# Four squares more on GpSimd, and a context unit moved into the next phase's first pair

## The chip, the cores and the metric

One core of one Trainium2 chip. The metric is the device time of one launch in microseconds (us), as the median of the runs. TensorE (PE in the profile) does the matrix products, VectorE is DVE, ScalarE is ACT, GpSimd is POOL, SyncE is SP. PEld is the weight load of TensorE.

## The reference, cut to what matters

A two-layer backbone over 512 latent and 256 context tokens of width 1024. Each layer has a half-step SwiGLU feed-forward part, a token mixer and a second feed-forward part; each begins with a modulated RMSNorm of the stream that the part before has just updated:

```
def rmsnorm(x, w):
    y = xf * lax.rsqrt(jnp.mean(xf * xf, axis=-1, keepdims=True) + EPS)
def modulate(x, w, shift, scale):
    return rmsnorm(x, w) * (1 + scale) + shift
x   = x   + 0.5 * g1  * swiglu(modulate(x,   nw[0], sh1, sc1), ffn1_up[l], ffn1_down[l])
ctx = ctx + 0.5 * cg1 * swiglu(modulate(ctx, nw[0], ch1, cs1), ffn1_up[l], ffn1_down[l])
```

## The kernel before

The stream `x` lies in SBUF with the 1024 channels on partitions, as DC = 8 chunks of 128 channels, and 768 tokens along the free dimension (512 latent, then 256 context). Products keep fp32 accuracy with three terms: weights are split into `whi` and `wlo`, activations into `hhi` and `hlo` (or `mhi`, `mlo`), and hi·hi, hi·lo and lo·hi are added. A *unit* is one 128-channel output of a phase, two units are a *pair*. ACT makes the high part of a unit's weights (`split_hi`), DVE the low part (`split_lo`).

A list `plan` of phases (`up`, `down`, `proj`, `gates`, `out`) sets the order of work, and each engine has its own instruction order written out by hand, tied to the others by counting semaphores. Five phases end before a norm that another phase needs: the last third of `down` three times and `out` twice. Each of these five ends with a *tail*: its last four units, 0 to 3, are computed first for one part of the tokens and then for the other. For four tails (called tails 1 to 4 here, in order of time) the parts are the 512 latent and the 256 context tokens (`BOTH`), for tail 5 they are the two halves of 256 latent tokens (`LATENT_HALVES`). Tails 1, 3 and 4 have units of 6 chunks (18 products a part), tails 2 and 5 units of 8 chunks (24 products a part). Tails 1 and 4 go before `proj`, the others before `up`.

In a tail, TensorE's order before the change is: units 0 to 3 of the first part; unit 0 of the second part; the first norm sum; unit 1; `norm_spread` of the first part (transposes that put 1/rms of the tokens into PSUM); units 2 and 3. Then comes the next phase's `first_pair` (line 1313): it waits for the low weights of both its units (`lo_split`), and then takes chunk after chunk of the first part's new activations, for both units at once: four products with `hhi`, then two with `hlo`. Between its chunks 1 and 2 stands the second norm sum, and before chunk 4 (before chunk 7 in tail 5) the second `norm_spread`. Then come the chunks 8 to 15, those of the second part.

A norm sum (line 1343) adds the squares of a token over all channels. ACT makes the squares (`square_ahead`, line 1578), POOL adds those of chunks 0 to 5 into `ssq` (line 2045), and TensorE multiplies `ssq` and the two last squares by a column of ones, three products of one column for each 128 tokens. A fp32 product shows as two records in the trace.

The new activations of chunk i: DVE scales `x` by 1/rms (`scaled`, line 1826), ACT adds the shift and rounds (`hhi`, line 1617). For an even chunk DVE makes `hlo` (`rest`, line 1836), for an odd one ACT makes the shifted value once more (line 1620) and POOL subtracts (`odd_chunks`, line 2057). On DVE the order around the first spread is `norm_chunk(0)`, `split_lo` of the second unit of the next phase, `norm_chunk(1)`, which scales chunk 1 and then makes `hlo` of chunk 0:

```
dve.wait_ge(bc_ready, ph["norm"] + 1)
norm_chunk(ph, 0)
split_lo(*second_unit(nxt))
norm_chunk(ph, 1)
```

`update_ahead` on DVE (line 1870) adds a finished unit to `x`. In an `up` phase with modulation jobs SP's queue waits with `load_mod` for the tail's last unit (`w_used`), with the weights of the third and fourth unit queued behind it.

Of the kernel before, what the change touches and what calls it, by code (L numbers as in the profile page):

```python
# [191 lines left out]
def build(nc, t):  # L192
# [289 lines left out]
    for ph_ in plan:  # L482
        if last_norm_out(ph_):
            ph_.update(norm=norm, sq=sq_count, used=used_count, split=split)
            two = ph_["ahead"] is not None
            norm, split = norm + 1 + two, split + two
            sq_count, used_count = sq_count + (DC + DC // 2 if two else DC), used_count + (DC if two else SQ_ADDED)
    LAST_NORM = plan[-1]["norm"]

    def cond_of(part):  # L490
# [662 lines left out]
    with ctx:  # L1153
# [110 lines left out]
        def _(pe):  # L1264
# [81 lines left out]
                mm.then_inc(var_ready, 1)  # L1346

            def norm_sum_ahead(ph, half):
                norm_sum((ph["ahead"][half],), ph["used"] + SQ_ADDED + 2 * half, ph["sq"] + DC + half * DC // 2)

            def norm_spread(n, parts, jobs):

# [70 lines left out]
            first_sums(0)  # L1423
            pe.wait_ge(xt_used, NBLK)

            def second_half(n_ph):


                if n_ph == 0:
                    return first_inside  # L1430

                def inside(n_pt, k):
                    before = plan[n_ph - 1]
                    if before["ahead"]:
                        if (n_pt, k) == (0, 2):
                            norm_sum_ahead(before, 1)
                        if (n_pt, k) == (0, 4 if before["ahead"] is BOTH else DC - 1):
                            if before["ahead"] is LATENT_HALVES:
                                a = 3 * plan[n_ph]["layer"] + 2 * plan[n_ph]["ffn"]
                                pe.wait_ge(ht_ready, h_base(a) + DC)  # L1440
                            norm_spread(before["norm"] + 1, before["ahead"][1:], jobs_before(before))
                return inside
# [25 lines left out]
            def tail(ph, kk):  # L1468
                for s in range(DC // 2):
                    products_ahead(ph, s, ph["ahead"][0], kk)  # L1470
                products_ahead(ph, 0, ph["ahead"][1], kk)
                norm_sum_ahead(ph, 0)
                products_ahead(ph, 1, ph["ahead"][1], kk)
                norm_spread(ph["norm"], ph["ahead"][:1], jobs_before(ph))
                products_ahead(ph, 2, ph["ahead"][1], kk)
                products_ahead(ph, 3, ph["ahead"][1], kk)

            for n_ph, ph in enumerate(plan):
                l, kind, u0, p0, j0 = ph["layer"], ph["kind"], ph["unit"], ph["pair"], ph["job"]
# [65 lines left out]
        def _(act):  # L1545
# [22 lines left out]
            def square_ahead(ph, s, half):  # L1568


                t0, c = ph["ahead"][half]
                j = DC // 2 + s
                if half and s % 2:
                    act.wait_ge(pair_free, ph["pair"] + 3 + s // 2)
                else:
                    act.wait_ge(ahead_x, 6 * ph["split"] + half * DC // 2 + s // (1 + half) + 1)
                act.wait_ge(sq_used, ph["used"] + (j - 1 if s < 2 or half == 0 else j + 1))
                nc.scalar.activation(sq[:, s % 2, t0:t0 + c], x[:, j * NT + t0:j * NT + t0 + c],  # L1578
                                     ACT.Square).then_inc(sq_ready, 1)

            def tail(ph):
# [14 lines left out]
                norm_chunk(ph, 1)  # L1596
                square_ahead(ph, 2, 1)
                norm_chunk(ph, 2)
                square_ahead(ph, 3, 1)
                norm_chunk(ph, 3)  # L1600
                root(ph["norm"] + 1, ph["ahead"][1:])
                for i in range(4, 2 * DC):
                    norm_chunk(ph, i)

            def root(n, parts):
# [16 lines left out]
            def norm_chunk(ph, i):  # L1622
                nxt, which = following(ph)
                hi_chunk(i, 3 * nxt["layer"] + which, nxt["layer"], which, norm_parts(nxt),
                         h_row)
# [108 lines left out]
        def _(dve):  # L1734
# [140 lines left out]
            def tail(ph):  # L1875
# [16 lines left out]
                norm_chunk(ph, 2)  # L1892
                update_ahead(ph, 2, 1)
                norm_chunk(ph, 3)
                update_ahead(ph, 3, 1)
                norm_chunk(ph, 4)
                norm_chunk(ph, 5)
                reciprocals(ph["norm"] + 1, ph["ahead"][1:])
                norm_chunk(ph, 6)
                norm_chunk(ph, 7)  # L1900
                dve.wait_ge(bc_ready, ph["norm"] + 2)
                for i in range(DC, 2 * DC):
                    norm_chunk(ph, i)
# [133 lines left out]
        def _(pool):  # L2037
# [7 lines left out]
                nc.gpsimd.tensor_tensor(ssq[:, t0:t0 + c], ssq[:, t0:t0 + c], sq[:, j % 2, t0:t0 + c],  # L2045
                                        ALU.add).then_inc(sq_used, 1)

            def odd_chunks(a, parts):


                for i in range(1, 2 * DC, 2):
                    e, j = chunk_at(a, i)
                    t0, m = parts[e]
                    col = slice(j * NT + t0, j * NT + t0 + m)
# [83 lines left out]
            for ph in plan:  # L2138
# [24 lines left out]
                elif last_norm_out(ph):  # L2163
# [3 lines left out]

                    for j in range(DC // 2 if ph["ahead"] else SQ_ADDED):
                        add_squares(j, phase_parts(ph), ph["sq"] + j + 1, ph["used"] + j + 1)
                    for half in range(2 if ph["ahead"] else 0):  # L2170
                        for s in range(2):
                            add_squares(DC // 2 + s, (ph["ahead"][half],), ph["sq"] + DC // 2 * (1 + half) + s + 1,
                                        ph["used"] + DC // 2 + 2 * half + s + 1)
                    if ph["ahead"]:
                        nxt, which = following(ph)
                        odd_chunks(3 * nxt["layer"] + which, norm_parts(nxt))

# [39 lines left out]
```

## Time and profile before

| | |
|---|---|
| median of 3 runs | 2982.85 us (2982.1 to 2983.05) |
| profiled execution | 2981.54 us, of which the span is 2979.3 us |
| busy share of the span | PE 99%, PEld 84%, DVE 52%, ACT 28%, POOL 8% |
| granted TensorE clock, mean | 0.996 |
| chain that ended last | PE 94%, DVE 2%, ACT 2%, issue 1% |

The span is what the trace covers; the time of the profiled execution is 2.2 us more. In the rows a timeline line is: start in us, duration in us, engine, line, operation, output and inputs with their shapes, count; in brackets the idle time before it and what ended it. Records of one engine overlap, so a step is read from start to start.

### The profile page before, as it was taken

To read this page: it belongs to the slowest core of one execution; us is meant where nothing else is said; L and a number is where in the kernel's file an instruction comes from. 1 tells how busy PE (TensorE), PEld (TensorE's weight loads), DVE (VectorE), ACT (ScalarE), POOL (GpSimd) and SP (SyncE) were. 2 spreads that over 40 slices of the span, in tenths; PEclk is the share of its full clock that TensorE was granted. 3 is DMA by queue.
4 is the path that set the end of the run, shared out by engine and by line. 5 is a ranking of instruction groups with operands and counts; after the bars stand their busy time and mean duration, and the time that the engine had idled before them with its cause. 6 is when DMAs were issued, how large, how long until landed. Compare 5 with 4: busy or idle time off the path is not lost.

```text
span 2979.3 us, 41799 instructions
## 1 busy us (share of the span) xinstructions
PE 2935.7 (99%) x16424; PEld 2507.0 (84%) x16424; DVE 1544.0 (52%) x2553; ACT 827.9 (28%) x1145; POOL 250.6 (8%) x253
## 2 busy tenths in 40 slices
PE   7999999999999999999999999999999999999998
PEld 6888888888888888888888888888888778888886
DVE  4676776556343357777765752222245644433333
ACT  4211212243332242112112421121234343422223
POOL 1000000113500020000001100000021500200001
PEclk9999999999999999999999999999999999999998
DMA  8344335121112224344342432222113123333331
GB/s 253 113 120 128 99 113 161 53 65 43 40 46 63 74 78 141 115 133 120 113 142 64 121 91 64 64 62 66 51 43 86 40 71 99 88 102 92 99 90 65
DMA packets 455682, 273.65 MB, mean 92 GB/s; under 512 B 9818, under 2 KB 453892, under 8 KB 455556
## 3 DMA queue, kind: packets, MB, share of 16 engines
q1 hardware_dynamic: 453348, 267.90, 31.5%
q10 hardware_dynamic: 2208, 4.00, 0.4%
q8 instruction: 88, 1.44, 0.2%
q14 instruction: 38, 0.31, 0.0%
HBM read 269.77 MB, written 2.10 MB: 91 GB/s over the span
## 4 chain that ended last, share of the span: by engine, by line
PE 94%; DVE 2%; ACT 2%; issue 1%; DMA 0%; SPq 0%; POOL 0%; DVEq 0%; ACTq 0%; POOLq 0%
PE ps L1274 55%; PE ps L1281 28%; PE ps L1459 3%; PE ps L1313 2%; PE ps L1464 1%; PE ps L720 1%; PE ps L1343 1%; PE ps L700 1%; PE ps L689 1%; DMA wraw<-in_ffn_up 0%; PE ps L602 0%; ACT hhi L1617 0%; ACT whi L1553 0%; DVE x L2001 0%; PE ps L727 0%
## 5 line engine op out<-in xcount | busy, mean ns | idle before, releaser
L1274 PE MATMUL ps<-hhi,whi 128*128 128x512 f32 x3136 | 889.2, 351 | 1.0 <-ACT whi L1553 1.0
L1274 PE MATMUL ps<-hlo,whi 128*128 128x512 f32 x3136 | 879.7, 348 | 0.0
L1740 DVE TENSOR_TENSOR wlo<-wraw,whi 128x1024 fp32r<-128x1024 f32 x371 | 457.5, 1233 | 600.7 <-ACT whi L1553 597.8
L1553 ACT ACTIVATE whi<-wraw 128x1024 fp32r<-128x1024 f32 x371 | 391.5, 1056 | 920.5 <-PE ps L1281 883.9
L1281 PE MATMUL ps<-hhi,wlo 128*128 128x512 f32 x3136 | 627.9, 349 | 0.0
L1274 PEld LDWEIGHTS ps<-hhi,whi 128*128 128x128 f32 x3136 | 500.5, 188 | 86.2 <-issue 6.2
L1281 PEld LDWEIGHTS ps<-hhi,wlo 128*128 128x128 f32 x3136 | 499.6, 188 | 82.1 <-issue 3.2
L1274 PEld LDWEIGHTS ps<-hlo,whi 128*128 128x128 f32 x3136 | 500.4, 188 | 79.7 <-issue 0.5
L1754 DVE SCALAR_TENSOR_TENSOR macc<-modraw,cond,macc 128x256 f32<-128x256 f32 x896 | 366.4, 479 | 0.1
L1274 PE MATMUL ps<-mhi,whi 128*128 128x512 f32 (+1 forms) x1184 | 333.9, 349 | 4.2 <-DVE mlo L1991 3.0
L1274 PE MATMUL ps<-mlo,whi 128*128 128x512 f32 (+1 forms) x1184 | 332.3, 348 | 0.0
L1987 DVE TENSOR_TENSOR mtmp<-ps,stmp 128x512 f32<-128x512 f32 (+1 forms) x154 | 82.7, 573 | 303.0 <-ACT stmp L1691 303.0
L1281 PE MATMUL ps<-mhi,wlo 128*128 128x512 f32 (+1 forms) x1184 | 234.5, 348 | 0.0
L1691 ACT ACTIVATE stmp<-ps 128x512 f32<-128x512 f32 (+1 forms) x154 | 70.7, 504 | 555.1 <-PE ps L1281 555.1
L1274 PEld LDWEIGHTS ps<-mhi,whi 128*128 128x128 f32 x1184 | 188.9, 188 | 37.3 <-DVE mlo L1991 5.1
L1281 PEld LDWEIGHTS ps<-mhi,wlo 128*128 128x128 f32 x1184 | 189.0, 188 | 30.6
L1274 PEld LDWEIGHTS ps<-mlo,whi 128*128 128x128 f32 x1184 | 189.0, 188 | 30.2
L2135 POOL MEMSET ssq<- 128x768 f32 x6 | 4.4, 740 | 2225.8 <-PE ps L1281 1854.6
L2001 DVE SCALAR_TENSOR_TENSOR x<-ps,gate,x 128x512 f32<-128x512 f32 (+3 forms) x156 | 89.9, 635 | 147.5 <-PE ps L1281 147.5
L1991 DVE TENSOR_TENSOR mlo<-mtmp,mhi 128x768 f32 (+3 forms) x88 | 78.5, 892 | 91.1 <-ACT mhi L1695 91.1
L1695 ACT ACTIVATE mhi<-mtmp 128x768 f32 (+3 forms) x88 | 69.8, 793 | 108.2 <-DVE mtmp L1987 108.2
L2045 POOL TENSOR_TENSOR ssq<-ssq,sq 128x512 f32<-128x512 f32 (+2 forms) x46 | 73.4, 1595 | 142.8 <-ACT sq L1578 76.0
(193 smaller groups left out, 2256.2 us busy)
## 6 DMA issues: line engine op xcount, KB each, us to landing
wraw<-in_ffn_up SPq DMA_DIRECT2D x176, 512.0 KB, 3.9
modraw<-in_w_mod SPq DMA_DIRECT2D x64, 1024.0 KB, 5.2
wraw<-in_ffn_down SPq DMA_DIRECT2D x64, 512.0 KB, 4.1
wraw<-in_w_in SPq DMA_DIRECT2D x64, 512.0 KB, 4.0
wraw<-in_ffn_down SPq DMA_DIRECT2D x32, 384.0 KB, 3.3
first_mod<-in_w_mod SPq DMA_DIRECT2D x8, 1024.0 KB, 11.9
wraw<-in_w_out SPq DMA_DIRECT2D x16, 512.0 KB, 3.8
wraw<-in_w_br_pool SPq DMA_DIRECT2D x16, 256.0 KB, 2.7
```

Source lines behind the costliest of these rows:

```text
L1274: nc.tensor.matmul(o, whi[:, slot, k, :], a[:, k * NT + t0:k * NT + t0 + n], start=(k == 0 and a is hi), stop=False)
L1281: mm = nc.tensor.matmul(o, wlo[:, slot, k, :], hi[:, k * NT + t0:k * NT + t0 + n], start=False, stop=k == kk - 1)
L1459: nc.tensor.matmul(o, hi[:, slot, k, :], a[:, k * NT + t0:k * NT + t0 + n], start=(k == 0 and a is mhi), stop=False)
L1553: nc.scalar.activation(whi[:, slot2], wraw[:, slot4], ACT.Copy).then_inc(hi_split, 1)
L1691: ins = nc.scalar.activation(stmp[:, h, pt[0]:pt[0] + pt[1]], pair_ps(buf, 0, pt), ACT.Silu)
L1695: nc.scalar.activation(mhi[:, ds((2 * i + h) * NT, c)], mtmp[:, h, 0:c], ACT.Copy).then_inc(mhi_done, 1)
L1740: nc.vector.tensor_tensor(wlo[:, slot2], wraw[:, slot4], whi[:, slot2].bitcast(F32), ALU.subtract).then_inc(lo_split, 1)
L1754: ins = nc.vector.scalar_tensor_tensor(out=macc[:, buf, c, :], in0=modraw[:, buf, k, :], scalar=cond[:, c * DC + k:c * DC + k + 1], in1=ma ...
L1987: ins = nc.vector.tensor_tensor(mtmp[:, h, pt[0]:pt[0] + pt[1]], pair_ps(buf, 1, pt), stmp[:, h, pt[0]:pt[0] + pt[1]], ALU.mult)
L1991: nc.vector.tensor_tensor(mlo[:, ds((2 * i + h) * NT, c)], mtmp[:, h, 0:c], mhi[:, ds((2 * i + h) * NT, c)].bitcast(F32), ALU.subtract).th ...
L2001: ins = nc.vector.scalar_tensor_tensor(out=x[:, ds(n * NT + t0, m)], in0=pair_ps(buf, s, (t0, m)), scalar=gate[:, ds(e * DC + n, 1)], in1= ...
L2045: nc.gpsimd.tensor_tensor(ssq[:, t0:t0 + c], ssq[:, t0:t0 + c], sq[:, j % 2, t0:t0 + c], ALU.add).then_inc(sq_used, 1)
```

## The change

For every tail: POOL adds all eight squares of each part, so that TensorE's sum is one product for each 128 tokens; unit 1 of the second part goes before the first sum and unit 2 before the first spread; unit 3 of the second part goes between chunks 1 and 2 of the next `first_pair`; the second sum moves from before chunk 2 to before chunk 5, the second spread to before chunk 7 in all five tails. ACT, DVE and POOL get matching orders, and the count of `sq_used` grows by 4 for each tail.

```
@@ plan counts
-            sq_count, used_count = sq_count + (DC + DC // 2 if two else DC), used_count + (DC if two else SQ_ADDED)
+            sq_count, used_count = sq_count + (DC + DC // 2 if two else DC), used_count + (DC + DC // 2 if two else SQ_ADDED)
@@ TensorE
             def norm_sum_ahead(ph, half):
-                norm_sum((ph["ahead"][half],), ph["used"] + SQ_ADDED + 2 * half, ph["sq"] + DC + half * DC // 2)
+                blocks_in = part_blocks(ph["ahead"][half])
+                pe.wait_ge(sq_used, ph["used"] + DC + half * DC // 2)
+                for b in blocks_in:
+                    mm = nc.tensor.matmul(bank(7, 256 + b, 1), ssq[:, b * P:(b + 1) * P], ones[:, 0:1],
+                                          start=True, stop=True)
+                mm.then_inc(var_ready, 1)
...
+            def ahead_chunks(ph):
+                return THIRDS[ph["third"]][1] if ph["kind"] == "down" else DC
...
                         if (n_pt, k) == (0, 2):
+                            products_ahead(before, 3, before["ahead"][1], ahead_chunks(before))
+                        if (n_pt, k) == (0, 5):
                             norm_sum_ahead(before, 1)
-                        if (n_pt, k) == (0, 4 if before["ahead"] is BOTH else DC - 1):
+                        if (n_pt, k) == (0, DC - 1):
...
                 products_ahead(ph, 0, ph["ahead"][1], kk)
+                products_ahead(ph, 1, ph["ahead"][1], kk)
                 norm_sum_ahead(ph, 0)
-                products_ahead(ph, 1, ph["ahead"][1], kk)
+                products_ahead(ph, 2, ph["ahead"][1], kk)
                 norm_spread(ph["norm"], ph["ahead"][:1], jobs_before(ph))
-                products_ahead(ph, 2, ph["ahead"][1], kk)
-                products_ahead(ph, 3, ph["ahead"][1], kk)
@@ ScalarE
-                act.wait_ge(sq_used, ph["used"] + (j - 1 if s < 2 or half == 0 else j + 1))
+                act.wait_ge(sq_used, ph["used"] + (j - 1 if s < 2 or half == 0 else j + 3))
...
                 norm_chunk(ph, 2)
+                norm_chunk(ph, 3)
+                norm_chunk(ph, 4)
                 square_ahead(ph, 3, 1)
-                norm_chunk(ph, 3)
+                norm_chunk(ph, 5)
+                norm_chunk(ph, 6)
                 root(ph["norm"] + 1, ph["ahead"][1:])
-                for i in range(4, 2 * DC):
+                for i in range(7, 2 * DC):
@@ VectorE
                 norm_chunk(ph, 3)
+                norm_chunk(ph, 4)
                 update_ahead(ph, 3, 1)
-                norm_chunk(ph, 4)
                 norm_chunk(ph, 5)
-                reciprocals(ph["norm"] + 1, ph["ahead"][1:])
                 norm_chunk(ph, 6)
                 norm_chunk(ph, 7)
+                reciprocals(ph["norm"] + 1, ph["ahead"][1:])
                 dve.wait_ge(bc_ready, ph["norm"] + 2)
@@ GpSimd
-            def odd_chunks(a, parts):
-                for i in range(1, 2 * DC, 2):
+            def odd_chunks(a, parts, chunks=range(1, 2 * DC, 2)):
+                for i in chunks:
...
-                    for half in range(2 if ph["ahead"] else 0):
-                        for s in range(2):
-                            add_squares(DC // 2 + s, (ph["ahead"][half],), ph["sq"] + DC // 2 * (1 + half) + s + 1,
-                                        ph["used"] + DC // 2 + 2 * half + s + 1)
...
+                        for s in range(DC // 2):
+                            add_ahead(s, 0)
+                        add_ahead(0, 1)
+                        add_ahead(1, 1)
+                        odd_chunks(a, norm_parts(nxt), (1,))
+                        add_ahead(2, 1)
+                        odd_chunks(a, norm_parts(nxt), (3,))
+                        add_ahead(3, 1)
+                        odd_chunks(a, norm_parts(nxt), range(5, 2 * DC, 2))
```

## Rows read from the trace of the kernel before

**Rows 1.** The page: busy time, and the chain that ended last.

```profile
PE 2935.7 (99%) x16424; PEld 2507.0 (84%) x16424; DVE 1544.0 (52%) x2553; ACT 827.9 (28%) x1145; POOL 250.6 (8%) x253
PE 94%; DVE 2%; ACT 2%; issue 1%; DMA 0%; SPq 0%; POOL 0%; DVEq 0%; ACTq 0%; POOLq 0%
```

**Rows 2.** Timeline of PE, tail 1.

```profile
595.73 0.95 PE L1343 MATMUL ps<-ones,ssq 128*128 128x1 f32 x8
596.53 1.93 PE L1343 MATMUL ps<-ones,sq 128*128 128x1 f32 x16
598.32 0.36 PE L1459 MATMUL ps<-mhi,whi 128*128 128x256 f32 x1
...
600.53 0.60 PE L1357 MATMUL ps<-ident,tok 128*128 128x128 f32 x4
...
605.27 0.39 PE L1313 MATMUL ps<-hhi,whi 128*128 128x512 f32 x1
...
608.02 0.50 PE L1343 MATMUL ps<-ones,ssq 128*128 128x1 f32 x4
608.38 1.21 PE L1343 MATMUL ps<-ones,sq 128*128 128x1 f32 x8
609.46 0.48 PE L1313 MATMUL ps<-hhi,whi 128*128 128x512 f32 x1
...
612.38 0.40 PE L1357 MATMUL ps<-ident,tok 128*128 128x128 f32 x2
...
623.91 0.59 PE L1274 MATMUL ps<-hhi,whi 128*128 128x512 f32 x2
```

**Rows 3.** Timeline of DVE, tail 1, around the first spread.

```profile
601.16 0.75 DVE L1826 SCALAR_TENSOR_TENSOR htmp<-x,amul,ps 128x512 f32<-128x512 f32 x1
602.64 1.23 DVE L1740 TENSOR_TENSOR wlo<-wraw,whi 128x1024 fp32r<-128x1024 f32 x1 [0.73 <-ACT whi L1553]
603.78 0.74 DVE L1826 SCALAR_TENSOR_TENSOR mtmp<-x,amul,ps 128x512 f32<-128x512 f32 x1
604.44 0.75 DVE L1836 SCALAR_TENSOR_TENSOR hlo<-htmp,modv,hhi 128x512 fp32r<-128x512 f32 x1
```

**Rows 4.** Timelines of ACT and POOL, tail 1: last square of the first part, a POOL addition, chunk 1.

```profile
594.59 0.63 ACT L1578 ACTIVATE sq<-x 128x512 f32<-128x512 f32 x1 [3.44 <-DVE x L1870]
590.37 1.29 POOL L2045 TENSOR_TENSOR ssq<-ssq,sq 128x512 f32<-128x512 f32 x1 [2.50 <-ACT sq L1578]
606.04 1.31 POOL L2057 TENSOR_TENSOR hlo<-mtmp,hhi 128x512 fp32r<-128x512 f32 x1 [3.56 <-ACT mtmp L1620]
```

**Rows 5.** Timeline of PE, tail 5, from its first spread to its first pair's end.

```profile
2581.87 0.38 PE L1357 MATMUL ps<-ident,tok 128*128 128x128 f32 x2
...
2590.45 0.36 PE L1313 MATMUL ps<-hhi,whi 128*128 128x256 f32 x1
...
2594.07 0.38 PE L1357 MATMUL ps<-ident,tok 128*128 128x128 f32 x2
...
2603.30 0.47 PE L1274 MATMUL ps<-hhi,whi 128*128 128x512 f32 x1
```

**Rows 6.** Timeline of PE, tail 2.

```profile
1089.29 0.60 PE L1357 MATMUL ps<-ident,tok 128*128 128x128 f32 x4
1095.47 0.39 PE L1313 MATMUL ps<-hhi,whi 128*128 128x512 f32 x1
1099.47 0.48 PE L1313 MATMUL ps<-hhi,whi 128*128 128x512 f32 x1
1113.76 0.60 PE L1274 MATMUL ps<-hhi,whi 128*128 128x512 f32 x2
```

**Rows 7.** Timeline of PE, the second unit of the phase behind tail 3.

```profile
1688.53 0.62 PE L1274 MATMUL ps<-hhi,whi 128*128 128x512 f32 x2 [0.48 <-ACT whi L1553]
```

**Rows 8.** Busy time in a stretch of tail 4 (stretch, its length, PE, PEld, DVE, ACT, POOL, granted clock, DMA share, GB/s), and PE's first products.

```profile
2223.00:2225.00 2.00, 2.00 (x12) 2.00 (x11) 0.50 (x2) 0.35 (x2) 0.00 (x0) 0.50 0.00 0
25.53 0.77 PE L1313 MATMUL ps<-hhi,whi 128*128 128x512 f32 x1 [3.82 <-DVE wlo L1740]
```

More of the change, by code:

```diff
@@ L2169, in _, with add_ahead @@
                         add_squares(j, phase_parts(ph), ph["sq"] + j + 1, ph["used"] + j + 1)
-                    for half in range(2 if ph["ahead"] else 0):
-                        for s in range(2):
-                            add_squares(DC // 2 + s, (ph["ahead"][half],), ph["sq"] + DC // 2 * (1 + half) + s + 1,
-                                        ph["used"] + DC // 2 + 2 * half + s + 1)
                     if ph["ahead"]:
                         nxt, which = following(ph)
-                        odd_chunks(3 * nxt["layer"] + which, norm_parts(nxt))
+                        a = 3 * nxt["layer"] + which
+                        def add_ahead(s, half):
+                            n = DC // 2 * (1 + half) + s + 1
+                            add_squares(DC // 2 + s, (ph["ahead"][half],), ph["sq"] + n, ph["used"] + n)
+                        for s in range(DC // 2):
[7 more added lines that the diff above has]
+                        odd_chunks(a, norm_parts(nxt), range(5, 2 * DC, 2))
 _INS = ["x", "c", "ctx", "c_ctx", "w_mod", "b_mod", "norm_w", "ffn1_up", "ffn1_down", "w_in", "w_af_up", "b_af",
```

## The prediction

> **What bounds the kernel.** I read the busy totals and the chain that ended last first: TensorE is busy 99% of the span and the chain runs through it for 94% [rows 1]. So work taken from TensorE is worth its own time, and any new gap on it costs its own time. The change touches only the five tails and what follows them, so I then read the timelines of the engines in each tail. In tail 1 TensorE has no gap from 595.73 to 623.91 [rows 2]: sum, unit 1, spread, units 2 and 3, first pair. The reader is to see how it keeps going: after the first spread at 600.53 two context units, 4.39 us of products up to 605.27, cover the making of chunk 0 and of the low weights that the first pair needs.
>
> **What is removed.** The first sum loses its 16 records on the squares, 596.53 to 598.32: 1.79 us. The second loses 8, 608.38 to 609.46: 1.08 us, some 0.2 of it a wait [rows 2]. In tail 5 both sums are for two blocks each, so they lose 8 records each, about 0.9 apiece. If nothing else moved: 4 x 2.7 + 0.4 (the wait in tails 1 and 3) + 1.8 = about 13 us.
>
> **What POOL gets.** Four additions more in a tail, two of each part. An addition of 512 columns takes 1.29 us and starts 0.7 after its square starts. The last square of the first part starts at 594.59 [rows 4], so its addition would end near 594.59 + 0.71 + 1.29 = 596.6. The new sum stands behind unit 1, at 595.73 + 2.2 = 597.9. It doesn't wait: unit 1 hides the addition with 1.3 us to spare; without this cover it would cost up to 0.9. In the second part an addition is shorter, and the sum that needs it stands three chunks (4.1 us) behind unit 3. Cost of these edits: nothing.
>
> **The first spread and what follows it.** A context unit of a 6-chunk tail takes (605.27 - 600.53 - 0.35 for the four transposes) / 2 = 2.20 us [rows 2]. Unit 2 now goes ahead of the spread, and the sum is 1.79 shorter: the spread moves from 600.53 to 600.53 - 1.79 + 2.20 = 600.94, and TensorE stands at the first pair at 601.29, not at 605.27. Nothing is left to cover what it needs there. DVE began chunk 0 0.63 us after the spread's start (601.16 against 600.53), hence now at 601.57. Its order is chunk 0, low weights of the second unit, chunk 1, `hlo` of chunk 0. From [rows 3]: 0.66 from one scaling to the next instruction (603.78 to 604.44), 1.14 from the low weights to the scaling (602.64 to 603.78). So the low weights start at 602.23 and end 1.23 later, at 603.46. Their high part is no limit: it waits for unit 1, which is done earlier than before, and I get it by 601.3. TensorE starts at 603.5: **a gap of 2.2 us**.
>
> One chunk of 512 columns takes (608.02 - 605.27) / 2 = 1.375 us [rows 2], two thirds of it with `hhi`, 0.92. `hhi` of chunk 0 is used up at 604.4. Chunk 1's scaling starts at 603.37, `hlo` of chunk 0 at 604.03 and ends at 604.78: **a gap of 0.4**, and chunk 0 ends at 605.3. The odd chunk's path over ACT and POOL took from 603.78 [rows 3] to 606.04 + 1.31 = 607.35 [rows 4], 3.57 us; from 603.37 that is 606.94 and with the semaphore 607.0. TensorE wants it at 605.3 + 0.92 = 606.2: **a gap of 0.8**. Chunk 1 ends at 607.45, and unit 3 of the context brings chunk 2 to 607.45 + 2.20 = 609.65. Before it began at 609.46 [rows 2]. So all that the two sums gave, and more, has gone into gaps of 3.4 us. The other chunks of the first part come in time: unit 3 is their cover.
>
> **The second spread.** It now stands before chunk 7. From 609.65: chunks 2 to 4 take 4.12, the short sum 0.4, chunks 5 and 6 2.75, so the spread is at 616.9, against 612.38 [rows 2]. Chunks 8 to 15 can only be scaled behind it. What this costs needs no model: tail 5 of the kernel before has its spread at this very place, with the same 256-column chunks behind it. There the first pair ends at 2603.30, 9.23 us after the spread at 2594.07 [rows 5]. For tail 1: 616.9 + 9.23 = 626.15, against 623.91: **2.24 us later**. Without the lateness TensorE would need 0.2 + 1.375 + the 5.8 of the eight chunks, 7.4 us; so 1.85 of it is gap.
>
> **Sum over the tails.** Tails 3 and 4 have the shapes of tail 1: 2.24 each. Tail 2 has units of (1095.47 - 1089.29 - 0.35) / 2 = 2.92. Its spread goes to 1089.29 - 1.79 + 2.92 = 1090.42, chunk 1 ends 6.51 behind that (607.45 - 600.94), unit 3 at 1099.85 (before 1099.47), the second spread at 1107.1, the end at 1116.35 against 1113.76 [rows 6]: 2.6. The phase behind tails 2 and 3 gives DVE modulation jobs before it lets ACT split the next unit; behind tail 3 TensorE already waits 0.48 for that split [rows 7]. DVE now ends its chunks about 3.3 us later in tail 2, so I put the same half microsecond there and no change behind tail 3. SP's modulation load waits for unit 3 and is issued some 4.3 us later in tails 2 and 3, with two weight loads behind it, but DVE reaches the jobs as much later, so it is hidden; uncovered, one load would cost some us, and the range keeps it. Tail 5: units of 2.9 us and chunks of 0.69. Its spread goes from 2581.87 to about 2583.9, the same three gaps come to 3.0, chunk 2 starts at 2591.4 against 2590.45, the second spread at 2595.3 against 2594.07, and the rest is unchanged [rows 5]: 1.2. Sum: 3 x 2.24 + 2.6 + 0.5 + 1.2 = **11.0 us slower**.
>
> **The clock.** In tail 4 TensorE was granted 0.50 (its lower level, 1.2 GHz) between 2223 and 2225 with no gap, behind the sum of one-column products; behind the 3.82 us gap at the kernel's start a 512-column product took 0.77 instead of 0.39 [rows 8]. Tail 4 lasts 1.2 us longer than tail 1 for it. A tail now has a shorter sum but a gap of 2.2 us, so I leave the number of such stretches at one in five: 0.
>
> The Trainium skill ("TensorE: Matmul & The Clock Gate", section "Why this matters for your kernels") advises against idle gaps between bursts of products, since the clock falls to half behind them. By it the new gaps could each bring a slow stretch; that is a rival below.
>
> **Rivals.**
> (a) The gaps don't appear, the sums' time is won: 2982.85 - 13 = 2970. Needs chunk 0 and the low weights within 0.35 us of the spread, where DVE alone needs 2.5. A weaker form decides the sign: if the gaps behind both spreads (5.3 us a tail) were under half of that, the 2.7 saved would win. For it speaks only that I put the times together from rows of another order. 0.04.
> (b) The second spread's lateness is hidden by something that I don't see and only the first gaps count: 0.6 x 4 + 1.3 = some 3 to 4 us slower in all, 2986. Against it stands tail 5's own row. 0.07.
> (c) The clock falls in most tails. A stretch at half clock costs up to 1.2 us as in tail 4, but overlaps with gaps: 3 to 5 more us, 2997 to 2999. 0.2.
> (d) The modulation load or the jobs behind tails 2 and 3 delay TensorE by some us more: 2997. 0.06.
> Forecast as summed: 0.63.
>
> **The numbers.** The sum was made in one profiled execution of 2981.54 us, a span of 2979.3; the median is 2982.85, so 11.0 gives 2993.9. Its own bounds: gaps between the bare ones and those plus queueing, about 2.5 us down and 3 up. With (c) and (d) above and part of (b) below: 2988 to 3000. A difference of 0.2% (6 us) is about what a measurement of this kernel tells from none: slower than 2988.8 has (c), (d) and nearly all of the forecast, 0.87; within 0.2% 0.09; faster 0.04.
>
> **What would show it.** In the trace after: sums of 8 and 4 records and none on `sq`; behind each first spread a gap of about 2.2 us before the first pair, released by DVE's `wlo`, then 0.4 by DVE's `hlo` and 0.8 by POOL's; behind the second spread four small gaps and an end 9.2 us after it; in tail 1 the next phase starting 2.2 us later by its distance from the tail's start. Wrong would be the prediction if the first pair starts right behind the spread, or if the part behind the second spread takes near 7.4 us.

## The result, and the profile after

Median of six runs 2993.55 us (2990.71 to 2995.29), against 2982.9 us (2979.61 to 2983.53) for six runs of the kernel before beside them: ratio 1.0036, interval 1.0026 to 1.0047. The kernel became 10.7 us slower; 11.0 were forecast. The profiled execution took 2990.71 us, the shortest of the six; its span is 2988.9 us.

The page of the kernel after, busy time and chain, and, from the view of waits, the two of TensorE's that grew (us in total, times, longest):

```profile
PE 2929.6 (98%) x16312; PEld 2495.1 (83%) x16312; DVE 1543.7 (52%) x2553; ACT 829.3 (28%) x1145; POOL 268.9 (9%) x273
PE 93%; DVE 3%; ACT 2%; issue 1%; DMA 0%; POOL 0%; SPq 0%; DVEq 0%; ACTq 0%; POOLq 0%
...
PE ps L1313 <- DVE wlo L1754: 13.7, 6, 3.8
PE ps L1313 <- POOL hlo L2071: 6.1, 17, 0.5
```

TensorE is busy 6.1 us less than before, with 112 records less, and the span is 9.6 us longer [rows 1]. POOL is busy 18 us more. The first pair (line 1313) now waits for low weights six times: once at the kernel's start, as before [rows 8], and once in each tail, 9.9 us in all.

The timeline of PE in tail 1 of the kernel after, from the gap at which each tail can be laid over the same one of another kernel (0.80, for `whi` of one of its units; before it stands at 581.22):

```profile
580.66 0.47 PE L1471 MATMUL ps<-mhi,whi 128*128 128x512 f32 x1 [0.80 <-ACT whi L1577]
...
597.29 0.95 PE L1354 MATMUL ps<-ones,ssq 128*128 128x1 f32 x8
598.10 0.36 PE L1471 MATMUL ps<-mhi,whi_more 128*128 128x256 f32 x1
...
600.33 0.60 PE L1364 MATMUL ps<-ident,tok 128*128 128x128 f32 x4
602.95 0.47 PE L1313 MATMUL ps<-hhi,whi 128*128 128x512 f32 x1 [2.02 <-DVE wlo L1754]
...
604.22 0.74 PE L1313 MATMUL ps<-hlo,whi 128*128 128x512 f32 x2
...
606.36 0.74 PE L1313 MATMUL ps<-hlo,whi 128*128 128x512 f32 x2 [0.48 <-POOL hlo L2071]
606.93 0.28 PE L1471 MATMUL ps<-mhi,whi_more 128*128 128x256 f32 x1
...
609.08 0.39 PE L1313 MATMUL ps<-hhi,whi 128*128 128x512 f32 x1
...
613.20 0.50 PE L1354 MATMUL ps<-ones,ssq 128*128 128x1 f32 x4
...
616.41 0.39 PE L1364 MATMUL ps<-ident,tok 128*128 128x128 f32 x2
...
619.59 0.51 PE L1313 MATMUL ps<-hlo,whi 128*128 128x256 f32 x2 [0.19 <-POOL hlo L2071]
622.49 0.39 PE L1313 MATMUL ps<-hlo,whi 128*128 128x256 f32 x1 [0.37 <-POOL hlo L2071]
623.95 0.39 PE L1313 MATMUL ps<-hlo,whi 128*128 128x256 f32 x1 [0.47 <-POOL hlo L2071]
...
625.64 0.58 PE L1274 MATMUL ps<-hhi,whi 128*128 128x512 f32 x2
```

Against [rows 2] the short sums are there: 8 records, then the next unit 0.81 later. Behind the spread TensorE stands still where two units stood before. Unit 3 follows at 606.93, and the second spread comes 16.08 us after the first, where it was 11.85. The three gaps behind it end when POOL delivers a low part. The tail is 44.98 us long (580.66 to 625.64), against 42.69.

DVE in the same stretch of the kernel after:

```profile
600.96 0.75 DVE L1840 SCALAR_TENSOR_TENSOR htmp<-x,amul,ps 128x512 f32<-128x512 f32 x1 [1.85 <-PE ps L1364]
601.63 1.22 DVE L1754 TENSOR_TENSOR wlo<-wraw,whi 128x1024 fp32r<-128x1024 f32 x1
602.76 0.74 DVE L1840 SCALAR_TENSOR_TENSOR mtmp<-x,amul,ps 128x512 f32<-128x512 f32 x1
603.42 0.75 DVE L1850 SCALAR_TENSOR_TENSOR hlo<-htmp,modv,hhi 128x512 fp32r<-128x512 f32 x1
...
605.13 0.74 DVE L1840 SCALAR_TENSOR_TENSOR mtmp<-x,amul,ps 128x512 f32<-128x512 f32 x1
...
606.32 1.23 DVE L1850 SCALAR_TENSOR_TENSOR hlo<-htmp,modv,hhi 128x512 fp32r<-128x512 f32 x1 [0.44 <-ACT hhi L1631]
...
616.83 0.48 DVE L1840 SCALAR_TENSOR_TENSOR htmp<-x,amul,ps 128x256 f32<-128x256 f32 x1 [2.64 <-PE ps L1364]
```

The first four are in the order of [rows 3], and the low weights, 601.63 to 602.85, are what the first pair waits for. The last row is chunk 8: DVE had been idle for 2.64 us, waiting for the second spread. It is the row to read the end from: the next phase's second pair starts 8.81 us after it (625.64 - 616.83). Before, chunk 8 was scaled at 614.34, and the end came 9.57 after it with TensorE never idle.

POOL in tail 1 of the kernel after, the last addition that the first sum needs and two operations beside chunk 2:

```profile
594.74 1.30 POOL L2059 TENSOR_TENSOR ssq<-ssq,sq 128x512 f32<-128x512 f32 x1 [2.21 <-ACT sq L1589]
...
605.02 1.28 POOL L2071 TENSOR_TENSOR hlo<-mtmp,hhi 128x512 fp32r<-128x512 f32 x1 [4.49 <-ACT mtmp L1634]
606.26 0.73 POOL L2059 TENSOR_TENSOR ssq<-ssq,sq 128x256 f32<-128x256 f32 x1
```

The addition ends at 596.04, 1.25 us before the sum.

### The profile page after: what moved, and what is told of

Read it like the earlier page. It is cut to its first block, busy times and chain, and to the rows that moved or that the text cites. A ratio compares the mean times of both kernels' runs of the same rounds, so it can differ in the third digit from the quotient of the medians.

```text
span 2988.9 us, 41615 instructions
## 1 busy us (share of the span) xinstructions
PE 2929.6 (98%) x16312; PEld 2495.1 (83%) x16312; DVE 1543.7 (52%) x2553; ACT 829.3 (28%) x1145; POOL 268.9 (9%) x273
## 4 chain that ended last, share of the span: by engine, by line
PE 93%; DVE 3%; ACT 2%; issue 1%; DMA 0%; POOL 0%; SPq 0%; DVEq 0%; ACTq 0%; POOLq 0%
PE ps L1274 55%; PE ps L1281 28%; PE ps L1471 3%; PE ps L1313 2%; PE ps L1476 1%; PE ps L720 1%; PE ps L700 1%; PE ps L689 1%; DVE htmp L1840 1%; ACT hhi L1631 0%; DMA wraw<-in_ffn_up 0%; DVE macc L1768 0%; PE ps L602 0%; ACT whi L1564 0%; DVE x L2015 0%
## 5 line engine op out<-in xcount | busy, mean ns | idle before, releaser
L2059 POOL TENSOR_TENSOR ssq<-ssq,sq 128x512 f32<-128x512 f32 (+2 forms) x66 | 92.6, 1403 | 135.1 <-ACT sq L1589 67.0
```

## The experiments

My theory going in was that TensorE waits where unit 3 and unit 2 used to cover it, and the second spread comes so late that chunk 8 sets the end; GpSimd's additions cost nothing. The rivals: the additions, the place of the second spread alone, or the clock. Each kernel was timed in alternation with the kernel before on the same chip. A tail's length in the traces tells more than the median, and the table gives it for four tails, from the gap named above (0.80 us, in tail 5 some 0.9) to the first product of the next phase's second pair (tail 2 has no such gap). Medians are in us.

| kernel | median (before beside it) | ratio, interval | length of tails 1, 3, 4, 5 |
|---|---|---|---|
| before | 2982.9 | | 42.69, 42.69, 43.88, 36.88 |
| after | 2993.55 (2982.9) | 1.0036, 1.0026 to 1.0047 | 44.98, 45.56, 45.57, 39.19 |
| after, again | 2993.15 (2980.77) | 1.0039, 1.0025 to 1.0053 | 45.38, 45.42, 45.39, 39.11 |
| unit 3 back | 2978.54 (2979.99) | 0.9992, 0.9983 to 1.0001 | 42.83, 42.83, 42.84, 36.48 |
| spread early | 2993.48 (2979.99) | 1.0039, 1.0025 to 1.0052 | 44.02, 44.02, 44.63, 41.62 |
| both | 2980.4 (2979.99) | 0.9996, 0.9987 to 1.0005 | 42.85, 42.85, 42.84, 37.74 |
| order of before | 2981.26 (2979.99) | 1.0000, 0.9991 to 1.0009 | 43.56, 43.58, 43.54, 37.00 |
| sums three times | 3012.53 (2980.77) | 1.0104, 1.0089 to 1.0120 | 51.77, 49.62, 49.94, 40.01 |
| gap filled | 2991.78 (2980.77) | 1.0032, 1.0021 to 1.0043 | 44.97, 44.98, 44.99, 38.24 |
| unit 3 back, spread before 6 | 2974.92 (2980.77) | 0.9981, 0.9972 to 0.9990 | 41.48, 41.46, 41.45, 36.05 |
| low weights first | 2989.4 (2981.43) | 1.0025, 1.0015 to 1.0035 | 45.81, 45.77, 45.68, 37.27 |
| unit 3 back, spread before 6, low weights first | 2974.47 (2981.43) | 0.9975, 0.9966 to 0.9984 | 41.17, 41.20, 41.18, 35.35 |

**Unit 3 back.** The changed kernel with one step undone on TensorE:

```
@@ first_pair
-                        if (n_pt, k) == (0, 2):
-                            products_ahead(before, 3, before["ahead"][1], ahead_chunks(before))
@@ tail, behind the first spread
                 norm_spread(ph["norm"], ph["ahead"][:1], jobs_before(ph))
+                products_ahead(ph, 3, ph["ahead"][1], kk)
```

> The changed kernel with one thing put back: unit 3 of the second part stands between the first spread and the first pair again, and not between chunks 1 and 2. Short sums, all additions on GpSimd and the late second spread stay. My theory (nothing covers chunk 0 and the low weights behind the first spread): the gap before the first pair, 2.02 us in each of tails 1 to 4 and 1.76 in tail 5, goes to zero, the gaps for the low parts of chunks 0 and 1 (0.4 and 0.8) stay and so do those behind the second spread: 2993.6 - 9.8 = 2983.7 us, within 1.5, about the kernel before. Rival 1 (the loss comes from GpSimd's four additions more in each tail, through VectorE instructions that take 1.2 us instead of 0.75 while GpSimd works): all additions stay, so at most 1 us is won, 2992 to 2994. Rival 2 (the loss is the half clock in tails 3, 4 and 5): some 2 us are won, 2991 to 2992.

Timeline of PE in tail 1 of this kernel:

```profile
600.54 0.60 PE L1364 MATMUL ps<-ident,tok 128*128 128x128 f32 x4
...
603.16 0.47 PE L1313 MATMUL ps<-hhi,whi 128*128 128x512 f32 x1
...
614.48 0.38 PE L1364 MATMUL ps<-ident,tok 128*128 128x128 f32 x2
...
623.70 0.58 PE L1274 MATMUL ps<-hhi,whi 128*128 128x512 f32 x2
```

The first pair starts 2.62 us behind the spread, exactly as in the changed kernel, but a unit of work stands in between and the gap is gone. The tail is 2.15 us shorter, and the whole loss is gone with it: the ratio's interval holds 1. I had expected 9.8 us back and the ratios say 13. Tail 1, the one without a half-clock stretch, gives 2.15; the gap itself was 2.02, and the 0.3 for chunk 0's low part went too. Tails 3 to 5 give 2.7 each, since their half-clock stretches went as well. All of GpSimd's additions are still in, so they are not what the changed kernel loses. The short sums alone are no gain either as long as the second spread stands at chunk 7: it comes 13.94 us behind the first, and the three POOL gaps behind it stay.

**Spread early.** For tails 1 to 4 the second sum before chunk 4 and the second spread before chunk 5, with ACT's root behind chunk 4 and DVE's reciprocals before chunk 6:

```
-                        if (n_pt, k) == (0, 5):
+                        if (n_pt, k) == (0, 4):
...
-                        if (n_pt, k) == (0, DC - 1):
+                        if (n_pt, k) == (0, 5 if before["ahead"] is BOTH else DC - 1):
```

> The changed kernel with only the second sum and the second spread moved to before chunks 4 and 5 in tails 1 to 4 (tail 5 keeps its spread before chunk 7, its sum goes before chunk 4 too), with ScalarE's root and VectorE's reciprocal moved to match. My theory (1.85 us of gaps behind a spread that stands before chunk 7): the four gaps behind the second spread go in tails 1 to 4, 4 x 1.85 = 7.4 us are won: 2986.2 us, within 1.5; the 2.0 us gap before each first pair stays. Rival 1 (GpSimd's additions): nothing is won, 2993 to 2994. Rival 3 (the root between chunks 4 and 5 holds ScalarE up and makes chunk 5 or 6 late): part of the gain is lost, 2988 to 2991, and a gap stands before chunk 5 or 6.

ACT in tail 1 of this kernel, then DVE, then PE:

```profile
613.12 0.26 ACT L1620 ACTIVATE tok<-ps,eps 128x2 f32<-128x2 f32 x1 [2.15 <-PE ps L1354]
...
613.41 0.17 DVE L1801 RECIPROCAL tok<-tok 128x2 f32<-128x2 f32 x1 [1.08 <-ACT tok L1620]
...
616.51 0.47 DVE L1838 SCALAR_TENSOR_TENSOR htmp<-x,amul,ps 128x256 f32<-128x256 f32 x1
...
614.42 0.39 PE L1364 MATMUL ps<-ident,tok 128*128 128x128 f32 x2
```

I had expected 7.4 us back; none came, and a large part of what stood in the way is the expectation's rival 3. The spread moved two chunks, but tail 1 won only 0.96 us (44.98 to 44.02). ACT reaches the root before TensorE has the sum, and stands 2.15 us in front of chunk 5's `hhi`; DVE stands 1.08 at the reciprocals with the scalings of chunks 6 and 7 queued behind. DVE has no idle time in front of chunk 8 any more: chunk 8, at 616.51, is limited by DVE's own queue and not by the spread at 614.42. The end is 8.92 behind chunk 8 here too. In tail 5, where the new order met the halves of 256 tokens, 2.4 us were lost. The median moved by nothing: the wins in tails 1 to 4 (about 4 us), tail 5's loss, and a stretch of half clock in the middle of the kernel (granted 0.62 from 806 to 815, where the changed kernel has 1.00) about cancel. From the end of tail 1 to tail 2's first spread this trace takes 3.06 us more than the changed kernel's.

**Both.** The two edits together.

> Both edits of the two other kernels together. If the two gaps are separate causes, as I say, they add: 2993.6 - 9.8 - 7.4 = 2976.4 us, within 2, which is faster than the kernel before by 0.2%: the short sums' 12.9 us less the gaps of 1.2 us in each tail that are left. If one gap only hides the other, the time stays above 2981.

Not faster than unit 3 back alone, where 2976.4 us was expected. The second sum, PE in tail 1, and the POOL addition that it waits for:

```profile
612.94 0.61 PE L1354 MATMUL ps<-ones,ssq 128*128 128x1 f32 x4 [0.71 <-POOL ssq L2056]
...
611.74 1.15 POOL L2056 TENSOR_TENSOR ssq<-ssq,sq 128x256 f32<-128x256 f32 x1 [0.40 <-ACT sq L1588]
```

Once the sum stands before chunk 4, TensorE waits 0.71 us for POOL's last addition. POOL itself had been idle for 0.40 us: it waits for the square of unit 3, which ACT makes only at 611.26, behind chunk 4's `hhi`. Chunk 8 is scaled 2.10 us behind the second spread, as in the experiment before (2.09), with DVE busy up to it; counted from the tail's start that is no earlier than with unit 3 back alone (33.93 against 34.03), so the earlier spread is worth nothing here.

**Order of before.** TensorE's order of the kernel before, with the short sums and all additions on POOL; the second sum before chunk 4 and the second spread before chunk 5, the other engines' orders to match:

```
+                norm_sum_ahead(ph, 0)
                 products_ahead(ph, 1, ph["ahead"][1], kk)
-                norm_sum_ahead(ph, 0)
-                products_ahead(ph, 2, ph["ahead"][1], kk)
                 norm_spread(ph["norm"], ph["ahead"][:1], jobs_before(ph))
+                products_ahead(ph, 2, ph["ahead"][1], kk)
+                products_ahead(ph, 3, ph["ahead"][1], kk)
```

> TensorE's order of the kernel before (unit 0, first sum, unit 1, first spread, units 2 and 3, first pair), with the changed kernel's short sums and all additions on GpSimd; second sum before chunk 4, second spread before chunk 5 in tails 1 to 4. The first sum now waits for GpSimd's last addition by about 0.9 us in tails 1, 3 and 4, 0.25 in tail 2, not in tail 5. My theory: all three gaps at the first pair and those behind the second spread are gone in tails 1 to 4, and what is won is 1.79 - 0.9 + 1.0 = 1.9 in tails 1, 3 and 4, 2.4 in tail 2, 1.8 in tail 5: 2982.9 - 9.9 = 2973 us, within 1.5. Rival 1 (GpSimd's additions are what costs): it stays at 2983 or above.

PE in tail 1 of this kernel, then ACT and POOL:

```profile
596.24 1.05 PE L1354 MATMUL ps<-ones,ssq 128*128 128x1 f32 x8 [0.75 <-POOL ssq L2056]
...
608.94 0.50 PE L1313 MATMUL ps<-hhi,whi 128*128 128x512 f32 x1 [0.54 <-ACT hhi L1628]
...
610.97 0.74 PE L1313 MATMUL ps<-hlo,whi 128*128 128x512 f32 x2 [0.83 <-POOL hlo L2068]
...
607.86 0.42 ACT L1588 ACTIVATE sq<-x 128x256 f32<-128x256 f32 x1 [1.71 <-DVE x L1881]
...
609.64 1.27 POOL L2068 TENSOR_TENSOR hlo<-mtmp,hhi 128x512 fp32r<-128x512 f32 x1 [0.56 <-ACT mtmp L1631]
```

My expectation missed by 8 us, and by its time alone this kernel is what rival 1 foretold; only the trace tells them apart. It is the case in which the additions do cost something: without unit 1 as cover the first sum waits 0.75 us, near the 0.9 that the prediction put on that missing cover. The other two gaps are chunk 3's, and the additions are not their cause: POOL was idle for 0.56 us before chunk 3's `hlo`. In this order ACT makes the square of unit 3 before chunk 3 and stands 1.71 us for DVE's update of that unit, so that chunk 3, scaled at 604.99, gets its `hhi` only at 608.18. So moving unit 1 ahead of the sum was needed for the additions to be free; moving unit 2 ahead of the spread and unit 3 behind it was not.

**Changed again, and its sums three times.** The changed kernel once more beside the next ones, and a version in which each tail sum is computed three times over:

```
+                for again in range(3):
                     for b in blocks_in:
```

> The changed kernel itself, again, as the reference of this group on its chip. My theory and all rivals: the same 11 us over the kernel before as in the first measurement (ratio 1.0036), within 2.

> The changed kernel with each of TensorE's tail sums issued three times over (the same one-column products of the added squares, written to the same place), so that TensorE again has as many one-column records as in the kernel before, at the new places; the output is not touched. If the short sums are worth their own time where they stand (my theory): 16 records more before the first spread, 8 more before the second in tails 1 to 4, 8 and 8 in tail 5, at 0.112 each: 4 x 2.7 + 1.8 = 12.6 us slower than the changed kernel, 3003 to 3007 on the scale of 2993.6. If the production of chunks on VectorE, ScalarE and GpSimd is what bounds the tails, so that TensorE's sums are hidden in gaps: at most 4 us slower, since the second sums' 0.9 us would vanish in the gaps and only part of the first sums' would show.

PE's first sum in tail 1, then busy time in two stretches of it:

```profile
597.97 3.09 PE L1355 MATMUL ps<-ones,ssq 128*128 128x1 f32 x24
...
597.90:605.00 7.10, 7.10 (x45) 7.10 (x45) 1.54 (x4) 2.51 (x5) 1.47 (x2) 0.66 0.00 0
605.00:615.00 10.00, 7.98 (x30) 6.45 (x29) 6.79 (x9) 5.04 (x8) 3.27 (x3) 0.56 0.00 0
```

The changed kernel again is at 1.0039, within what was expected. The added records were expected to cost 12.6 us and the kernel lost 19.4. They cost about what they should (24 records in 3.09 us, the last 0.9 us of them at half clock); most of the rest goes with the clock, which is at its lower level for most of both stretches, in the first with TensorE busy all the time. In this trace the clock falls in each of tails 1 to 4, from 0.9 us before the end of the long run of one-column products to 0.8 us behind it, as it did behind one such run in [rows 8]; the kernel before has runs as long in tails 1 to 4, and it fell behind one of the four. The changed kernel's own short sums have 1.00 around them in tail 1.

**Gap filled.** Twelve needless products of 240 columns on an unused corner of PSUM, behind the first spread; nothing reads them.

```
+                for again in range(2):
+                    for k in range(6):
+                        nc.tensor.matmul(bank(7, 264, 240), hi[:, slot, k, :], mhi[:, k * NT:k * NT + 240],
+                                         start=True, stop=True)
```

> The changed kernel with 12 needless products of 240 columns (about 1.4 us) issued behind each first spread, where TensorE otherwise waits 2.0 us; their result is never read. They end before the low weights come, so that no work is displaced. If the half clock behind the gap in tails 3 to 5 comes from TensorE standing still there (rival c of the prediction): the granted clock stays at 1.00 in all five tails and the time falls by 0.6 in two tails and about 1 us in tail 5, some 2 us in all. If the lower clock comes by chance or from the fp32 sums: it shows as often as before and the time stays within 1 us.

The first pair in tail 1 of this kernel; then busy time in a stretch of tail 3 in it, and at the same place of the changed kernel's tail 3:

```profile
603.37 0.47 PE L1313 MATMUL ps<-hhi,whi 128*128 128x512 f32 x1 [0.68 <-DVE wlo L1759]
...
1663.50:1666.50 3.00, 2.74 (x10) 1.59 (x10) 2.83 (x5) 2.13 (x4) 1.03 (x1) 1.00 0.00 0
```

```profile
1663.00:1666.00 3.00, 3.00 (x8) 2.08 (x9) 2.89 (x5) 2.07 (x4) 0.97 (x1) 0.63 0.00 0
```

With 0.68 of the gap left, the first pair is still 2.62 us behind the spread, and tail 1 is as long as it was (44.97). What differs is the clock. In the changed kernel it falls to its lower level (0.50, 1.2 GHz) within 1.2 us of the gap's end in tails 3, 4 and 5, in its second trace in tails 1, 3, 4 and 5. With the gap filled it falls in none. Those tails become 0.4 to 0.6 us shorter and tail 5 0.9. So such a stretch costs about half a microsecond there, and all of them together 2.1 us in either trace of the changed kernel.

**Unit 3 back, spread before chunk 6.** Unit 3 back, and in tails 1 to 4 the second spread one chunk earlier; no other engine's order is touched.

```
-                        if (n_pt, k) == (0, DC - 1):
+                        if (n_pt, k) == (0, 6 if before["ahead"] is BOTH else DC - 1):
```

> The kernel with unit 3 of the second part put back between the first spread and the first pair, and besides the second spread one chunk earlier, before chunk 6, in tails 1 to 4. In the trace of the kernel with unit 3 back VectorE stands still for 2.0 us before chunk 8 until this spread comes, and the reciprocal it needs was done 0.3 us before the new place. The move of the sum, which made ScalarE wait in the kernels with the early spread, isn't made. My theory as it now stands (the first pair ends 8.8 us after chunk 8 is scaled, whatever the spread's place): chunk 8 is scaled 1.4 us earlier, each of tails 1 to 4 is 1.4 us shorter, 5.5 us in all: about 7 us under the kernel before, ratio 0.9976, within 1.5. Rival (a GpSimd or ScalarE queue bounds chunks 8 to 15 in itself): nothing is won over the kernel with unit 3 back.

DVE's chunk 8 in tail 1 of this kernel, then PE:

```profile
615.50 0.48 DVE L1839 SCALAR_TENSOR_TENSOR htmp<-x,amul,ps 128x256 f32<-128x256 f32 x1 [0.65 <-PE ps L1364]
...
615.09 0.38 PE L1364 MATMUL ps<-ident,tok 128*128 128x128 f32 x2
...
622.62 0.39 PE L1313 MATMUL ps<-hlo,whi 128*128 128x256 f32 x1 [0.28 <-POOL hlo L2070]
...
624.31 0.59 PE L1274 MATMUL ps<-hhi,whi 128*128 128x512 f32 x2
```

One chunk earlier (1.375 us) gives 1.35 to 1.39 a tail: 42.83 to 41.48. DVE's wait in front of chunk 8 has shrunk from 2.02 to 0.65 us, so this is also nearly all there is to win by the spread's place. The end is again 8.81 behind chunk 8. This kernel is faster than the kernel before, by 0.2%, and than the changed one.

**Low weights first.** DVE makes the second unit's low weights before it waits for the first spread.

```
+                split_lo(*second_unit(nxt))
                 dve.wait_ge(bc_ready, ph["norm"] + 1)
                 norm_chunk(ph, 0)
-                split_lo(*second_unit(nxt))
```

> The changed kernel with one swap on VectorE: the low weights of the next phase's second unit are made before the wait for the first spread, in the 1.85 us in which VectorE stands still, and not behind chunk 0. It asks whether the 2.0 us gap before the first pair is only this order. In tail 1 of the changed kernel the high weights are done at 600.5, so the low ones end at 601.75 and chunk 0 is scaled from 601.7 instead of 600.96; with ScalarE's 0.75 behind it hhi of chunk 0 is there at about 603.2, against the 602.95 at which the pair started. My theory (chunk 0 itself takes as long as the low weights): the gap stays, 2.2 to 2.3 us, now released by ScalarE's hhi; the low parts of chunks 0 and 1 come 0.4 earlier, so 0 to 0.3 us a tail are won: within 1.5 us of the changed kernel, 2991.5 to 2993.5. Rival (the order alone makes the gap): the gap falls under 1 us and some 6 us are won, 2987.

> The same swap in the kernel with unit 3 back and the second spread before chunk 6. There unit 3 covers the time until the first pair, so nothing waits for chunk 0's high part; the low parts of chunks 0 and 1, for which TensorE still waits some 0.1 and 0.5 us a tail, come 0.4 earlier. My theory: 0.3 to 0.5 us a tail are won, some 2 us in all, 2973 on the scale on which the kernel without the swap is at 2975 and the kernel before at 2981: ratio 0.9974, within 0.0005. Rival: a later queue takes it back and the ratio stays at 0.9981.

The changed kernel with it, tail 1: PE, then DVE; the last row is PE's first pair in the second kernel, unit 3 back with the spread before 6 and the same edit.

```profile
603.29 0.60 PE L1364 MATMUL ps<-ident,tok 128*128 128x128 f32 x4
606.30 0.47 PE L1313 MATMUL ps<-hhi,whi 128*128 128x512 f32 x1 [2.41 <-ACT hhi L1631]
...
603.52 1.23 DVE L1754 TENSOR_TENSOR wlo<-wraw,whi 128x1024 fp32r<-128x1024 f32 x1 [1.43 <-ACT whi L1564]
604.66 0.74 DVE L1840 SCALAR_TENSOR_TENSOR htmp<-x,amul,ps 128x512 f32<-128x512 f32 x1
```

```profile
604.81 0.47 PE L1313 MATMUL ps<-hhi,whi 128*128 128x512 f32 x1 [0.27 <-ACT hhi L1630]
```

The swap doesn't remove the gap, it changes its name: the low weights wait for ACT's high part until 603.52, are ready at 604.75, but chunk 0 is scaled behind them, and TensorE waits 2.41 us for `hhi`. So the gap is not a poor choice of DVE's order; the pair starts 2.62 us behind the spread in one order and 3.01 in the other. In tails 2 and 5, with units of 8 chunks, the swap brings it forward, but only by 0.3 us (2.62 to 2.29, 2.14 to 1.81). No order of these two operations closes the gap; what closed it in these runs was TensorE's own work. With unit 3 as cover the swap is worth 0.26 to 0.31 us in tails 1, 3 and 4 and 0.7 in tail 5, which the ratios (0.9981 and 0.9975, taken beside different runs of the kernel before) can't tell apart. In the changed kernel it leaves tails 1, 3 and 4 no shorter and tail 5 1.9 us shorter, of which 0.9 is a half-clock stretch that did not come; its interval overlaps the changed kernel's.

## Why the prediction was right

Tail 1 of the kernel after starts 0.56 us earlier, since the half-clock stretch at the kernel's start was shorter in that execution (3.4 us against 6.8). With 0.56 added, the prediction's times and the measured ones are:

| step, tail 1 | predicted | measured |
|---|---|---|
| first spread | 600.94 | 600.89 |
| first pair starts | 603.5 | 603.51 |
| chunk 2 starts, behind unit 3 | 609.65 | 609.64 |
| second spread | 616.9 | 616.97 |
| next phase, spread + 9.23 | 626.15 | 626.20 |

- **The sums.** As predicted: 16 and 8 records gone. The first sum lost 1.78 us (0.81 to the next unit, before 2.59).
- **POOL's additions at nothing.** Right, with 1.25 us to spare where 1.3 were forecast. The order of before shows the cover's worth: 0.75.
- **The first gaps.** 2.02, some 0.3 without a bracket, and 0.48, where 2.2, 0.4 and 0.8 were named. From start to start, which the sum rests on, the step is right to 0.1 us. The trace names the releasers of the two in brackets, DVE's `wlo` and POOL's `hlo`, as forecast; the one without a bracket ends at 604.22, just behind DVE's `hlo` (603.42 + 0.75).
- **The second spread.** Right, and its rule held in every kernel but the one before: where TensorE waits for chunks 8 to 15, the end is 8.8 to 8.9 behind chunk 8's scaling, with the spread before chunk 5, 6 or 7. The prediction named four small gaps; tail 1 has three.
- **The sum over tails.** Measured by lengths: 2.29, 2.63 (tail 2, from the ends of tails 1 and 2 and the shift), 2.87, 1.69 and 2.31, and 0.54 behind tail 2: 12.3 against 11.0. Tails 3 and 4 were forecast at 2.24 each, tail 5 at 1.2. Of the excess of 1.3, about 0.9 is the clock's, 2.1 for the new stretches less the 1.2 that tail 4 had before: with the gap filled, which took the stretches away, tails 1, 3 and 4 are all 44.97 to 44.99, so 2.3 over an undisturbed 42.69, and tail 5 is 1.36 over before.
- **The gap behind tail 2.** Forecast as half a microsecond for ACT's split, measured 0.54, with a bracket of 0.40 for `whi`. Behind tail 3 it is 0.39 against 0.48. No delay by the modulation load: rival (d) did not come.
- **The clock.** This step was the weak one. It said no net change in the number of half-clock stretches; there were three in the tails, against one before, and four in the second trace. Rival (c) was thus partly right, but mis-sized: it priced a stretch at up to 1.2 us, and behind the gap it costs 0.4 to 0.6, 0.9 in tail 5. The net is about one microsecond, since the kernel before pays 1.2 in its tail 4 [rows 8]. The advice of the Trainium skill ("TensorE: Matmul & The Clock Gate", section "Why this matters for your kernels") is against idle gaps longer than these, so by its letter the new gaps would have been harmless. Here the measurement decides: 0.63 granted behind the 2.02 us gap of tail 3, 1.00 where 0.68 us of the gap was left.
- **Rivals (a) and (b).** Both fell: the gaps are there, and the next phase is late by the second spread.

12.3 us in the tails became 9.6 in the span. 0.56 is the start. About 1.0 was regained between tails 2 and 3, where no gap and no granted clock differs, but the pace does: with 1.00 granted, TensorE's 512-column products start every 230.0 ns in some stretches of 100 us and more and every 233 to 234 ns in others. From 1150 to 1200 us it is 230.0 after and 233.5 before, from 1350 to 1400 it is 233.3 after and 230.0 before. The changed kernel's second trace has these stretches elsewhere (230.0 from 1350 to 1400) and regained nothing here, so this microsecond belongs to the execution and not to the change. What sets the pace stays open. About 1.2 us was regained in the last 20 us, where both executions are at half clock for different stretches. So the forecast met the median closer than its parts deserve, and that was luck: the clock's excess and these gains cancel. That the filled kernel is 1.4 us better in the median agrees with the clock's share, but is less than the intervals can tell.

## What to carry to other kernels

Work on the bounding engine that looks movable may be the cover of a dependent chain elsewhere: before it is moved, add up that chain from its releaser to its first user (here 2.6 us on DVE), and leave that much behind the releaser. Find the one instruction behind which the end always lies at a fixed distance (here chunk 8's scaling, 8.8 us), and judge each order by the time of that instruction; this holds only while the bounding engine waits behind it (in the kernel before, where TensorE never waits there, it is 9.57). When a step is moved earlier on one engine, an in-order queue elsewhere may then stand at it: the early root held ACT for 2.15 us where the spread was early, and unit 3's square held it for 1.71 us in the order of before.

## What the runs showed of the hardware that I had not expected

A gap on TensorE of 1.4 to 2.4 us before the first pair was followed by a half-clock stretch in three or four tails of five, and not always in the same ones for the same kernel: in 13 of 20 tails over the four traces (the changed kernel twice, spread early, low weights first; the kernel with its sums three times over is not counted). Where the gap was filled or other work stood in it, none of 30 tails had one there. A half-clock stretch also came with TensorE busy for the whole time, with one-column products (granted 0.66 over 7.1 us).

Of kernels with the same work in the middle, five had a half-clock stretch near 807 us, far from any tail, with TensorE busy throughout: granted 1.00 from 806 to 812 before and after, 0.72 with unit 3 back and the spread before 6, 0.62 from 806 to 815 with the spread early. It too goes with one-column products. Two norm sums of twelve such records stand there (line 727); this is the second, in the kernel with unit 3 back and the spread before 6:

```profile
805.93 1.39 PE L727 MATMUL ps<-ones,osq 128*128 128x1 f32 x12
```

In four of the five traces the clock falls 0.2 to 0.7 us behind the end of this sum (here at 807.4), in the fifth during it. The same two sums stand in the other traces without it, so they don't bring it every time, and what decides is not shown.

DVE's `hlo` of 512 columns takes 0.75 us alone and 1.23 us beside a POOL operation (the row at 606.32, with POOL's at 606.26), while the scaling at 605.13, which reads one operand from PSUM, keeps its 0.74 beside POOL's at 605.02. The Trainium skill ("GPSIMD Engine Reference", section "Specifications") names contention between GpSimd and VectorE instructions with two SBUF inputs; the rows agree and give its price here, 0.5 us an instruction. In these rows the instruction that starts second pays it: in the kernel with both edits DVE's `hlo` started at 611.57 and kept its 0.74, and POOL's addition of 256 columns, started at 611.74, took 1.15 instead of 0.73. In the tails it lay mostly beside TensorE's work.
